# Order of the expert weight loads inside a pair of experts (hybrid HGRN2 / GQA / MoE backbone)

## What was changed

Inside a pair the loads were issued as gate, up, down of the even expert, then gate, up, down of the odd one. Now they are issued as gate, up of the even, gate, up of the odd, down of the even, down of the odd. Slots, waits and the order of the other engines stay.

```diff
+import itertools
...
                 def fetch_pair(i, first):
-                    for par in range(2):
-                        for j in range(3):
+                    for js in ((0, 1), (2,)):
+                        for par, j in itertools.product(range(2), js):
                             s = EXPERT_SLOTS[par][j]
                             e = 2 * i + par
                             if first:
```

## The computation

```python
D_MODEL, D_EXPERT, N_EXPERTS, TOP_K = 1024, 512, 32, 2

def expert_block(args):
    toks, wts, e = args
    xb = x_pad[toks]
    hb = jax.nn.silu(xb @ w_gate[e]) * (xb @ w_up[e])
    return (hb @ w_down[e]) * wts[:, None].astype(xf.dtype)
```

## The kernel as it stood

| | |
|---|---|
| time, median of 3 | 2148.49 us (2147.69 to 2151.4) |
| profiled execution | 2145.39 us, span 2143.6 us |
| TensorE matmuls | 1757.6 us busy, 82% |
| VectorE / ScalarE | 532.7 us / 378.3 us |
| mean granted TensorE clock | 0.912 |
| DMA | 567.65 MB, 265 GB/s over the span |
| chain that ended last | PE 52%, DMA 32% (29% the up weights) |

### Its profile

The page is one execution under the profiler, slowest core; times in us unless marked ns, Lnnn a source line. Parts: engine busy times, 40 slices in busy tenths (PEclk is TensorE's granted clock), DMA queues, the critical chain, the costliest instruction groups (busy, mean ns, idle before and its releaser), DMA issues.

```text
span 2143.6 us, 21988 instructions
## 1 busy us (share of the span) xinstructions
PE 1757.6 (82%) x8598; PEld 857.3 (40%) x8598; DVE 532.7 (25%) x974; ACT 378.3 (18%) x614; POOL 134.7 (6%) x229
## 2 busy tenths in 40 slices
PE   2899797999997878787787399979976888888874
PEld 1445556544454323233232145657842222222221
DVE  1215876101225000010010324862132000000002
ACT  1312346200010000000000225453010000000001
POOL 1000000000011000000000100000001000000000
PEclk8899998999987998899898789989978999999997
DMA  8846111230379999999999711324265999999994
GB/s 305 260 176 217 39 56 43 118 105 26 128 281 363 408 404 410 411 413 413 409 414 418 287 58 59 118 59 158 94 243 205 416 421 417 417 418 416 421 412 157
DMA packets 117085, 567.65 MB, mean 265 GB/s; under 512 B 14720, under 2 KB 17024, under 8 KB 84256
## 3 DMA queue, kind: packets, MB, share of 16 engines
q1 hardware_dynamic: 95040, 516.81, 60.9%
q0 software_dynamic: 13504, 36.33, 5.4%
q10 hardware_dynamic: 8480, 13.64, 1.7%
HBM read 551.96 MB, written 21.07 MB: 267 GB/s over the span
## 4 chain that ended last, share of the span: by engine, by line
PE 52%; DMA 32%; DVE 9%; ACT 3%; issue 2%; SPq 1%; POOL 0%; DVEq 0%; POOLq 0%; ACTq 0%
PE ps L580 50%; DMA ring<-in_w_up 29%; DMA ring<-in_w_ada 1%; PE ps L757 1%; DVE scr L1240 1%; DVE scr L1242 1%; DMA scr<-moe_inputs,scr 1%; SPq L552 1%; DVE scr L1347 1%; DMA scr<-expert_outputs,scr 0%; DMA mod_rows<-scr 0%; PE ps L589 0%; DVE scr L1328 0%; DVE scr L1661 0%; DVE scr L1330 0%
## 5 line engine op out<-in xcount | busy, mean ns | idle before, releaser
L580 PE MATMUL ps<-ring,scr 128*32 128x512 f32 (+2 forms) x2240 | 592.1, 649 | 132.1 <-DMA ring<-in_w_up 128.1
L580 PE MATMUL ps<-scr 128*128 128x128 f32 (+5 forms) x2072 | 367.3, 462 | 94.8 <-DVE scr L1634 38.3
L580 PEld LDWEIGHTS ps<-ring,scr 128*32 128x32 f32 (+2 forms) x2240 | 188.3, 140 | 530.7 <-issue 472.7
L580 PE MATMUL ps<-xT,ring 128*128 128x512 f32 (+1 forms) x896 | 328.6, 524 | 6.8 <-ACT scr L1004 4.6
L580 PEld LDWEIGHTS ps<-scr 128*64 128x64 f32 (+3 forms) x2072 | 169.9, 155 | 239.2 <-issue 188.1
L1630 DVE TENSOR_TENSOR scr<-scr,ps 128x256 f32<-128x256 f32 x64 | 26.9, 421 | 882.1 <-ACT scr L1147 882.1
L580 PEld LDWEIGHTS ps<-xT,ring 128*128 128x128 f32 x896 | 172.3, 193 | 155.7 <-issue 144.0
L580 PE MATMUL ps<-ring,xT 128*128 128x512 f32 (+1 forms) x448 | 169.7, 536 | 2.9 <-DVE scr L1252 2.9
L1147 ACT ACTIVATE scr<-ps 128x256 f32<-128x256 f32 x64 | 24.6, 384 | 646.8 <-PE ps L580 646.8
L580 PEld LDWEIGHTS ps<-ring,xT 128*128 128x128 f32 x448 | 84.5, 192 | 79.6 <-issue 73.5
L1151 ACT COPY scr<-ps 128x512 f32<-128x512 f32 x64 | 37.5, 586 | 350.8 <-PE ps L580 350.8
(11 more groups left out here) (225 smaller groups left out, 1073.6 us busy)
## 6 DMA issues: line engine op xcount, KB each, us to landing
scr<-in_w_down SPq DMA_DIRECT2D x64, 2048.0 KB, 23.0
ring<-in_w_gate SPq DMA_DIRECT2D x64, 2048.0 KB, 17.6
ring<-in_w_up SPq DMA_DIRECT2D x64, 2048.0 KB, 22.8
ring<-in_w_ada SPq DMA_DIRECT2D x24, 2048.0 KB, 12.8
ring<-in_w_in SPq DMA_DIRECT2D x20, 2048.0 KB, 9.6
scr<-mod_rows POOLq DMA_DIRECT2D x24, 512.0 KB, 5.9
ring<-in_w_out SPq DMA_DIRECT2D x4, 2048.0 KB, 11.4
expert_outputs<-scr ACTq DMA_DIRECT2D x64, 128.0 KB, 7.9
```

Of the source, the lines that this page charges most:

```text
L580: return pe.matmul(o, a, b, start=first, stop=last)
```

## On the chip

The edit cost 1.2% of the run time.

The changed kernel takes 2174.7 us (median of 4, 2174.43 to 2175.4) against 2149.39 us (2147.69 to 2151.4): +25.3 us, ratio 1.0118, 95% interval 1.01 to 1.0135. Slower by 1.2%, clear of the noise.

The account below looks back on a forecast made before the run. The prediction took weight transfers at 420 GB/s to bound the expert loops. It added 25 us for the pairs and 7 us for the layer ends to 2148.5: about 2180 us, range 2154 to 2210.

Parts of the forecast that it names:

- The limit before: Expert loops before the change: weight transfers bound them at 420 GB/s; TensorE waits for up weights before each odd gate/up.
- The loop through TensorE: Expert pairs: even down, odd gate/up, next odd gate load, next even down weights take 30.7 us, leaving no reserve.
- about three transfers: Old order's gate loads: claimed reserve in the 17.6 us between issue and landing.
- The size of the loss in the middle pairs: Expert loops of two layers: 0.9 us a pair on average over 28 pairs, 25 us.
- the prediction's 30.0 us: Expert loops: time for a pair's six 2.1 MB weight transfers at 420 GB/s.
- the 9.6 us of a load in the mixers: Odd gate load in the new cycle: a 2 MB load finding its queue nearly idle lands in 9.6 us.
- The cold clock: After the gap ahead of the even down: gate/up 8.67 instead of 7.06 us, lengthening the cycle to about 32.3.
- The ends: Each layer's end: last gate/up starts one down, 3.6 us, after its up weights land; 7 us together.
- The other side: Expert loops: queue never runs dry, only the ends remain; 2146 us with a slightly better stream; chance of faster 0.04.

## Afterwards

### Why the prediction was right, and where it was off

**The outcome.** Slower was forecast, at 2180 us in a range of 2154 to 2210; 2174.7 was measured, +25.3 us where +32 had been said. The main cause is the even expert's down weights standing behind the odd expert's up weights. Since TensorE takes its work in order, the odd gate/up then waits for the even down, and the next odd gate load waits for that gate/up. A load order that put the even down one place earlier, ahead of the odd up weights, took 2149.7 us against 2149.5: no loss.

**The limit before.** The prediction took the weight stream as the limit, at 420 GB/s with TensorE idling in each pair of experts. Right: 2 us of extra matmuls in each pair of the kernel before cost nothing (2148.7 against 2151.8 us). That each odd gate/up waited for its up weights was read too widely: in layer 0's middle pairs the odd ones waited 0.8 us at most, and the wait lay ahead of the even ones.

**The loop through TensorE.** It said that the cycle even down, odd gate/up, next odd gate load, next even down weights would leave the queue no reserve. Right: the odd gate load's time from issue to landing fell from 20.0 and 17.0 us (layers 0 and 1, medians) to 8.9 and 8.6. The same 2 us in the changed kernel cost 43 us (2218.0 against 2174.7). And with three quarters of the even down taken out and matmuls on constants put into the wait, the pair came back from 33.34 and 31.95 us to 33.09 and 31.46, the old times, at 2151.9 us in all. The reserve before was "about three transfers" in the prediction; by its own numbers it was 17.6 - 9.6 = 8.0 us, or 1.6 transfers of 5.0 us.

**The size of the loss in the middle pairs: the step that missed.** For all pairs between the first and the last of each layer 0.9 us each, 25 us together, was forecast; 0.25 us in layer 0 and 0.54 in layer 1 were measured, 11 us together, and 10.7 by a run with the new order in all pairs but the last of each layer (2162.5 against 2151.8). The cycle was compared with one pair of layer 1, 30.7 us, taken for both layers. The stream really needed 31.4 us a pair there and 33.1 in layer 0, so that much of the loop's length was still hidden. At the measured 417 and 412 GB/s that is 13.1 and 13.6 MB a pair, of which the six weight matrices are 12.6; the rest, the experts' rows and outputs among it, was left out of the prediction's 30.0 us. The odd gate load was also put in with the 9.6 us of a load in the mixers, plus 10 us for the two behind it; from the gate's issue to the start of the even down 18.3 us passed (1725.88 to 1744.21), 1.3 less, and the gate load itself took 8.2. The Trainium skill, "DMA: Bandwidth & Descriptors", section "Latency and other measured facts", speaks of a fixed cost of about 2 us per DMA. The trace shows more: 8.2 us are 3.2 more than the 5.0 of one such load at 417 GB/s.

**The cold clock.** The prediction moved all idle time ahead of the even down and charged 1.6 us for the low clock. It was 2.0: the even down took 5.66 us where an odd one took 3.63. The windows show the clock at two levels, 0.50 (1.2 GHz) in the wait and 1.00 (2.4 GHz) ahead of it and again before the down has ended. In the Trainium skill, "TensorE: Matmul & The Clock Gate", section "Part 1: The HAM clock gate (the "warmup" mystery)", the clock has two levels, low after idling and high after sustained work. The trace agrees. The lines are from the changed kernel around its wait of 2122 to 2126.5 us (stretch, length, busy times, granted clock, DMA share, GB/s):

```profile
2122.00:2123.00 1.00, 0.08 (x1) 0.00 (x0) 0.76 (x2) 0.00 (x0) 0.00 (x0) 1.00 1.00 426
...
2125.00:2126.00 1.00, 0.00 (x0) 0.00 (x0) 0.00 (x0) 0.00 (x0) 0.00 (x0) 0.50 0.97 410
...
2131.00:2132.00 1.00, 1.00 (x8) 0.28 (x5) 0.00 (x0) 0.00 (x0) 0.00 (x0) 1.00 0.00 0
```

All 30 even downs behind such a wait (4.4 to 8.5 us of idle time) were slow. With matmuls on constants in the wait the kernel took 2167.3 us, 7.4 less, of which 4 in the middle; but 14 of the 30 were still slow, so the clock's whole share of the loss stays open.

**The ends.** At each layer's end one down of 3.6 us, 7 together, was forecast, because the last gate/up no longer starts when its weights land but one down later. It was 10.2 us: 2162.0 against 2151.8 with the new order in each layer's last pair alone. The mechanism was right, the term too small: the down that no longer hides is a cold one, 5.65 us in place of 3.63. Two errors of opposite sign, 14 us too much in the middle and 3 too little at the ends, brought the total as near as it came; that nearness is in part luck.

**The other side.** The way to no loss was a queue that never runs dry, so that only the ends remain. It didn't come about: at one gate issue the rate fell to 148 GB/s for 2 us. Its price of 2146 us doesn't follow from the prediction's own terms either, as 2148.5 and 7 for the ends are about 2155.

**What stays open.** The parts measured apart give 21 us of the 25.3, the loops in the profiles 22.0. Why a pair's surplus was 0.54 us in layer 1 and 0.25 in layer 0 was read from the stream's own time (31.4 and 33.1 us a pair) and wasn't tried by itself.

### What to carry to other kernels

Where loads fill slots that an in-order engine frees, follow the loop: landing, the work up to the release of the slot, issue, landing. Its length must stay well below the time that the stream needs for the same loads: in layer 1 it was 31.5 us at one place (from the even down at 1712.67 us to the next at 1744.21), the stream needed 31.4, and 0.54 us a pair were lost. The reserve is read from the time between issue and landing of the one load that hangs on the loop (odd gate, layer 1: 17.0 us before, 8.6 after), not from the median of all gate loads. That median was 11.5 us with the change and 9.6 in a kernel 7.4 us faster, with matmuls on constants in the wait. Bring weights in the order in which the engine uses them, or its queue turns a late load into a late release; and don't take idle time behind such a load for slack: 2 us of work in a pair that idles 5 us cost 43 us over the kernel.

### What the runs showed that was not expected

- Extra work in the kernel before cost nothing and seems even to have gained 0.1%: the ratio was 0.9987 (0.9978 to 0.9997) with about 2 us more matmuls in every pair, at a mean granted clock of 0.932 in place of 0.912.
- A change of load order can be free up to a point and then cost all at once: 0.2 us, within the noise, for the even down weights one place later, 25.3 for two.
- Matmuls on constants in the wait kept the clock up for about half of the even downs, and the idle time left behind them didn't alone decide which: with 0.34 us left one took 3.63 us, and with 2.65 us left 5.32, but with 3.15 us left another took 3.65. The same matmuls in the one pair without a wait for loads made the stretch up to the second even down 4.8 and 5.1 us longer.
